# Reordering the heads' stage of a hybrid decoder step: first chain, samples' value rows, S5 factors, S5 outputs, sums and page scores

### What is the reference?

```python
def _sb_block(q_blk, q_pos, k, v, k_pos, sb_bias):
    z = jnp.einsum('bqhd,bkhd->bhqk', q_blk.astype(jnp.float32), k.astype(jnp.float32)) / math.sqrt(SB_HEAD_DIM)
    z = z + sb_bias.astype(jnp.float32)[None, :, None, None]
    causal = k_pos[None, :] < q_pos[:, None]
    log_not_beta = jnp.where(causal, -jax.nn.softplus(z), 0.0)
    after = lax.cumsum(log_not_beta, axis=3, reverse=True) - log_not_beta
    a = jnp.where(causal, jnp.exp(jax.nn.log_sigmoid(z) + after), 0.0)
    return jnp.einsum('bhqk,bkhd->bqhd', a, v.astype(jnp.float32)).astype(v.dtype)
...
    y = jnp.einsum('gpn,btgn->btgp', cmat, hs).real + d_skip.astype(jnp.float32).reshape(SSM_GROUPS, SSM_GROUP) * ug
```

### What was edited?

`soft(0)` now comes ahead of reading the second half of the values on ScalarE; for that the samples' value rows of the last value block are multiplied first and have a semaphore of their own. The third S5 output factor, `output_gain(2)`, moves from ahead of the clamp of head 0 to among the key blocks, and the S5 outputs wait for each factor by itself. The first S5 output goes ahead of the scores of head 1. Each of the others, the samples' output, the memory sums and the two halves of the page scores are placed after the `cumulate` of one head; the last prompt output is cut in two. `memory_sums` writes the bank of the head outputs. On ScalarE each extra operation stands between the exponential of head h and the softplus of head h + 2, on VectorE between the clamp of a head and its split. The matrix products and their number stay.

```diff
@@ value_block @@
+                def tail():
+                    for j in range(4):
+                        kt = 4 * part + j
+                        ins = wide_three(aux[0:NS, 3, 2 * P * pair:2 * P * (pair + 1)],
+                                         (h_hi[:, kt, TP:T], h_lo[:, kt, TP:T]), weight(n, j, 2 * P),
+                                         kt == 0 and pair == 0, kt == KT - 1)
+                    return ins
+
+                if n == N_V + 3:
+                    second_half(n)
+                    tail().then_inc(vtail_done, 1)
...
-            def ssm_out_prompt(a):
-
-                if a == 0:
-                    pe.wait_ge(vtail_read, 1)
-                    pe.wait_ge(states_done, 4)
-                    pe.wait_ge(q_built, CH)
-                    pe.wait_ge(mt_built, 1)
-                if a >= 2:
-                    pe.wait_ge(y_read, a - 1)
+            def ssm_out_prompt(a, steps=range(CH)):
+
+                if steps[0] == 0:
+                    if a == 0:
+                        pe.wait_ge(vtail_read, 1)
+                        pe.wait_ge(states_done, 4)
+                        pe.wait_ge(mt_built, 1)
+                    if a == 1:
+                        pe.wait_ge(evacuated, 16)
+                    if a >= 2:
+                        pe.wait_ge(y_read, a - 1)
                 bank = y_bank(a)
-                for i in range(CH):
+                for i in steps:
+                    if a == 0:
+                        pe.wait_ge(q_built, i + 1)
                     for q in range(4):
                         k = 4 * a + q
                         pe.matmul(bank[group(q), P * i:P * (i + 1)], mt[:, k, group(i)], u2[:, k, :],
...
+                if steps[-1] == CH - 1:
+                    ins.then_inc(y_done, 1)
 
@@ values @@
+                if pair == 1:
+                    pe.wait_ge(root_done, 2)
@@ -972,38 +989,58 @@
             def memory_sums():
 
                 pe.wait_ge(acc_added, 4)
-                pe.wait_ge(y_read, AT + 1)
-                pe.matmul(pj[:, 3, 0:MT], ones, acc[:, 0:MT], start=True, stop=False)
-                pe.matmul(pj[:, 3, 0:MT], ones, acc[:, MT:2 * MT], start=False, stop=True).then_inc(stats_done, 1)
+                pe.wait_ge(o_read, 1)
+                pe.matmul(o_bank[:, 0:MT], ones, acc[:, 0:MT], start=True, stop=False)
+                pe.matmul(o_bank[:, 0:MT], ones, acc[:, MT:2 * MT], start=False, stop=True).then_inc(stats_done, 1)
 
             pe.wait_ge(never_built, 1)
             pe.wait_ge(consts_rounded, 1)
+            def decode_pages(first, last):
+                if first == 0:
+                    pe.wait_ge(y_read, AT + 1)
+                    pe.wait_ge(qdz_ready, 1)
+                for n in range(first, last):
+                    decode_scores(n)
+
             scores(0)
             value_block(N_V + 3)
+            ssm_out_prompt(0)
             scores(1)
-            ssm_out_prompt(0)
+
+            cumulate(0)
             ssm_out_prompt(1)
-            for h in range(HEADS + 1):
-                if h < HEADS:
-                    cumulate(h)
-                if h == HEADS - 1:
-                    turn_decode()
-                if h >= 2 and h % 2 == 0:
-                    values(h // 2 - 1)
-                if h < 2:
-                    ssm_out_prompt(h + 2)
-                if h == 2:
-                    ssm_out_samples()
-                if h == 3:
-                    memory_sums()
-                if h + 2 < HEADS:
-                    scores(h + 2)
-                if h in (4, 5):
-                    if h == 4:
-                        pe.wait_ge(root_done, 2)
-                        pe.wait_ge(qdz_ready, 1)
-                    for n in range(8 * (h - 4), 8 * (h - 3)):
-                        decode_scores(n)
+            scores(2)
+
+            cumulate(1)
+            ssm_out_prompt(2)
+            scores(3)
+
+            cumulate(2)
+            values(0)
+            ssm_out_prompt(3, range(0, 1))
+            scores(4)
+
+            cumulate(3)
+            ssm_out_prompt(3, range(1, CH))
+            memory_sums()
+            scores(5)
+
+            cumulate(4)
+            values(1)
+            ssm_out_samples()
+            scores(6)
+
+            cumulate(5)
+            decode_pages(0, 8)
+            scores(7)
+
+            cumulate(6)
+            values(2)
+            decode_pages(8, NS * PAGES)
+
+            cumulate(7)
+            turn_decode()
+            values(3)
 
@@ -1391,42 +1428,41 @@
                     act.wait_ge(m_scaled, kt + 1)
                     nc.scalar.activation(m_hi[:, kt, :], memx[:, kt, :], ACT.Copy).then_inc(m_hi_done, 1)
 
+            act.wait_ge(q_built, CH - 1)
+            act.wait_ge(vtail_done, 1)
+            nc.scalar.activation(vs, aux[0:NS, 3, :], ACT.Copy, scale=rinv_col[0:NS, 4:5]).then_inc(vtail_read, 1)
             soft(0)
-            act.wait_ge(q_built, CH)
-            act.wait_ge(block_done, N_V + 4)
-            nc.scalar.activation(vs, aux[0:NS, 3, :], ACT.Copy, scale=rinv_col[0:NS, 4:5]).then_inc(vtail_read, 1)
             read_values(1)
             high(17)
+            read_y(0)
             act.wait_ge(mem_loaded, 16)
             act.wait_ge(vs_done, 1)
             square_memory(0)
             square_memory(1)
-            read_y(0)
             soft(1)
-            read_y(1)
             for h in range(HEADS):
                 act.wait_ge(cum_done, h + 1)
                 for src, run in spans(h):
                     ins = nc.scalar.activation(run, src, ACT.Exp, bias=col("sb_bias", h))
                 ins.then_inc(a_exp, 1)
                 if h < 2:
+                    read_y(h + 1)
                     square_memory(h + 2)
                 if h == 3:
-                    root(1, rinv_m, pj[:, 3, 0:MT], D)
+                    read_y(3)
+                    root(1, rinv_m, o_bank[:, 0:MT], D)
+                if h == 4:
+                    act.wait_ge(y_done, AT + 1)
+                    nc.scalar.activation(yT[:, :, TP:T], pj[:, 3, 0:AT * NS].rearrange("p (a b) -> p a b", a=AT),
+                                         ACT.Copy).then_inc(y_read, 1)
+                if h == 5:
+                    high_memory(0, 4)
+                if h + 2 < HEADS:
+                    soft(h + 2)
                 if h == 6:
                     act.wait_ge(dscore_pg, NS * PAGES)
                     nc.scalar.activation(dq[:, :], pj[:, 3, 0:PAGES * P], ACT.Copy).then_inc(dq_copied, 1)
-                    high_memory(0, 4)
-                if h == 7:
                     high_memory(4, 8)
-                if h + 2 < HEADS:
-                    soft(h + 2)
-                if h < 2:
-                    read_y(h + 2)
-                if h == 2:
-                    act.wait_ge(y_done, AT + 1)
-                    nc.scalar.activation(yT[:, :, TP:T], pj[:, 3, 0:AT * NS].rearrange("p (a b) -> p a b", a=AT),
-                                         ACT.Copy).then_inc(y_read, 1)
 
             act.wait_ge(dz_ready, 1)
             order.done(nc.scalar.activation(dz[:, 1, :], dz[:, 1, :], ACT.Exp))
@@ order of VectorE @@
             add_skip()
             project_read(N_K)
+            output_gain(2)
             low(10)
...
-            output_gain(2)
...
             cap_scores(0)
             output_gain(3)
-            add_square(0, True, 2 * MT)
-            cap_scores(1)
             for h in range(HEADS):
-                if h >= 2:
+                if h >= 1:
                     cap_scores(h)
-                dve.wait_ge(soft_log, h + 1)
-                for src, run in spans(h):
-                    ins = stt(out=run, in0=src, scalar=col("sb_bias", h), in1=run, op0=ALU.add, op1=ALU.max)
-                ins.then_inc(soft_done, 1)
-                dve.wait_ge(soft_done, h + 1)
-                nc.vector.tensor_copy(sp_hi(h), sp[:, h % 4, :]).then_inc(sp_hi_done, 1)
-                dve.wait_ge(sp_hi_done, h + 1)
-                tt(sp_lo[:, h % 4, :], sp[:, h % 4, :], sp_hi(h).bitcast(F32), ALU.subtract).then_inc(sp_split, 1)
-                if h < 3:
-                    add_square(h + 1, False, 2 * MT)
-                if h >= 3 and h % 2 == 1:
-                    read_pair((h - 3) // 2)
+                if h == 1:
+                    add_square(0, True, 2 * MT)
+                    add_square(1, False, 2 * MT)
+                if h in (2, 3):
+                    add_square(h, False, 2 * MT)
                 if h == 4:
                     dve.wait_ge(consts_rounded, 1)
                     nc.vector.tensor_reduce(hmask[:, :], ident.rearrange("p (m h) -> p h m", h=HEADS), AX.X, ALU.add)
@@ -1937,7 +1965,16 @@
                     scale_memory(4, 8)
                 if h == 7:
                     split_memory(0, 4)
-
+                dve.wait_ge(soft_log, h + 1)
+                for src, run in spans(h):
+                    ins = stt(out=run, in0=src, scalar=col("sb_bias", h), in1=run, op0=ALU.add, op1=ALU.max)
```

(25 more changed lines are left out.)

### What did one profiled run look like?

One profiled execution on the slowest core, in us unless ns is written; L12 is line 12 of the kernel. 1 busy time (PEld: TensorE's weight loads), 2 busy tenths in 40 slices (PEclk: granted clock), 3 DMA queues, 4 the chain that ended last, 5 costly groups with the idle time before them and its releaser, 6 DMA issues.

```text
span 928.7 us, 17749 instructions
## 1 busy us (share of the span) xinstructions
PE 868.4 (94%) x7422; PEld 811.5 (87%) x7422; DVE 464.5 (50%) x660; ACT 334.1 (36%) x491; POOL 310.0 (33%) x241
## 2 busy tenths in 40 slices
PE   5999897989977899899899999999999999999996
PEld 5989896867776889799559989999999999999996
DVE  5979777666513743511233465555566666201013
ACT  6553314443733432321332443333333333322231
POOL 4100002000144665344003534444444444445450
PEclk9999998987989999999999999999999999999999
DMA  8221203233325348521841223222232322232322
GB/s 308 70 70 46 70 24 148 88 92 91 93 89 182 109 137 326 201 81 57 331 167 48 92 73 107 92 91 92 91 92 91 92 91 92 92 112 94 97 69 92
DMA packets 30457, 103.97 MB, mean 112 GB/s; under 512 B 3866, under 2 KB 6170, under 8 KB 27954
## 3 DMA queue, kind: packets, MB, share of 16 engines
q1 hardware_dynamic: 30386, 102.91, 33.1%
HBM read 96.28 MB, written 6.71 MB: 111 GB/s over the span
## 4 chain that ended last, share of the span: by engine, by line
PE 70%; issue 11%; DVE 7%; POOL 5%; DMA 3%; ACT 3%; SPq 1%; POOLq 0%; DVEq 0%; ACTq 0%
PE pj L624 19%; PE pj L626 19%; PE pj L625 19%; POOL w_lo L586 4%; DMA w_raw<-in 3%; DVE h_lo L1591 2%; PE pj L1175 2%; PE aux L1106 2%; PE aux L702 1%; PE aux L714 1%; PE aux L765 1%; PE pj L898 1%; DMA caches<-in 1%; SPq L557 1%; PE pj L1137 1%
## 5 line engine op out<-in xcount | busy, mean ns | idle before, releaser
L586 POOL TENSOR_TENSOR w_lo<-w_raw,w_hi 128x512 fp32r<-128x512 f32 x224 | 301.0, 1365 | 563.2 <-ACT w_hi L1246 563.2
L624 PE MATMUL pj<-h_hi,w_hi 128*128 128x260 f32 x1312 | 376.7, 287 | 16.4 <-POOL w_lo L586 10.2
L626 PE MATMUL pj<-h_hi,w_lo 128*128 128x260 f32 x1312 | 372.2, 284 | 0.0
L625 PE MATMUL pj<-h_lo,w_hi 128*128 128x260 f32 x1312 | 371.4, 283 | 0.0
L624 PEld LDWEIGHTS pj<-h_hi,w_hi 128*128 128x128 f32 x1312 | 248.8, 190 | 19.6 <-POOL w_lo L586 12.5
L1246 ACT ACTIVATE w_hi<-w_raw 128x1024 fp32r<-128x1024 f32 x125 | 132.0, 1056 | 339.7 <-PE pj L626 305.1
L625 PEld LDWEIGHTS pj<-h_lo,w_hi 128*128 128x128 f32 x1312 | 248.5, 189 | 0.5
L626 PEld LDWEIGHTS pj<-h_hi,w_lo 128*128 128x128 f32 x1312 | 248.6, 189 | 0.0
L626 PE MATMUL pj<-a_hi,w_lo 128*128 128x260 f32 x336 | 95.1, 283 | 0.0
L624 PE MATMUL pj<-a_hi,w_hi 128*128 128x260 f32 x336 | 95.0, 283 | 0.0
L625 PE MATMUL pj<-a_lo,w_hi 128*128 128x260 f32 x336 | 95.0, 283 | 0.0
(11 more groups left out here) (373 smaller groups left out, 1237.5 us busy)
## 6 DMA issues: line engine op xcount, KB each, us to landing
w_raw<-in SPq DMA_DIRECT2D x126, 512.0 KB, 3.5
caches<-in SPq DMA_DIRECT2D x14, 1024.0 KB, 12.4
kpg<-in SPq DMA_DIRECT2D x16, 256.0 KB, 3.0
vpg<-in SPq DMA_DIRECT2D x16, 256.0 KB, 3.0
x<-in SPq DMA_DIRECT2D x4, 520.0 KB, 7.8
out<-x SPq DMA_DIRECT2D x16, 130.0 KB, 1.9
out<-kT SPq DMA_DIRECT2D x1, 1040.0 KB
far<-in SPq DMA_DIRECT2D x1, 1024.0 KB, 4.9
```

The costliest lines, as they stand in the source:

```text
L586: nc.gpsimd.tensor_tensor(lo[:, part], w_raw[:, n % 4, part], hi[:, part].bitcast(F32), ALU.subtract).then_inc(lo_done, 1)
L624: pe.matmul(out, s_hi, m_hi_, start=first, stop=False)
L625: pe.matmul(out, s_hi, m_lo_, start=False, stop=False)
L626: ins = pe.matmul(out, s_lo, m_hi_, start=False, stop=last)
```

### How fast was the old version?

| | |
|---|---|
| time, median of 3 (range) | 928.23 us (927.63 to 929.48) |
| the profiled execution's own time | 930.51 us |
| its span | 928.7 us |
| TensorE matmul busy | 868.4 us (94%) |
| VectorE, ScalarE, GpSimd busy | 464.5, 334.1, 310.0 us |
| scores of head 0 on TensorE start | 143.53 us |
| clamp of head 7 on VectorE starts | 231.64 us |
| exponential of head 7 on ScalarE starts | 243.19 us (1.48 us long) |
| TensorE idle before scores of heads 1, 3, 7 | 4.87, 1.22, 1.83 us |
| TensorE idle before the memory sums | 1.86 us |
| granted TensorE clock, 153 to 166, 166 to 201, 201 to 215, 215 to 225, 225 to 235 us | 0.62, 0.99, 0.63, 1.00, 0.66 |
| mean busy share of the DMA engines, 199 to 203, 203 to 207, 207 to 211 us | 0.77, 0.73, 0.04 |

### Faster or slower?

Run time went down by 1.3%.

The changed kernel took 916.63 us, the median of four runs (914.40 to 919.72), beside 928.86 us for the kernel before on the same chip (927.63 to 929.85). The ratio is 0.9867, with a 95% interval of 0.9841 to 0.9893: 12.2 us less. In a second session it took 917.23 us beside 930.77 us, ratio 0.9871 (0.9837 to 0.9905).

A forecast was written before the change was run, and what follows sets the result against it. The prediction took the chain of the heads to bound the stage between 143.5 and 247 us, with no engine full. It summed 928.2 - 16 + 5.5 = 917.7, said 917.5 us, range 911.5 to 922.

The forecast's parts named there:

- No engine is full in the stage, the chain sets its end, and TensorE's rest follows: Between 143.5 and 247 us the chain of heads sets the end; what this stage gains or loses reaches the end whole.
- Head 1's scores near 156.2 us at full clock, head 2's clamp near 170 us: Beginning of the heads: scores from 158.55 us at lower clock, clamp from 179.26 us before; 9 us gained.
- The factor fits into VectorE's idle time among the key blocks: Third S5 factor, about 4.1 us, fits into VectorE's 5.93 us of idle time among the key blocks.
- A period of 8.70 us, with ScalarE's copy moved behind the exponential: Clamp 2 to clamp 3: 9.76 us before, 1.06 of it an S5 output copy; with the copy moved, 8.70 us.
- Clamp 7 was forecast near 215 us without the pages: Head 7's clamp on VectorE, at 231.64 us before, would come near 215 us, before counting what the key pages return.
- The pages return 5 to 6 us: Key pages load only after the samples' output; TensorE's wait and the lower clock at head 7 give back 5 to 6 us.
- The scores of head 7 were to stand about 4 us for the pages: TensorE stands before head 7's scores about 4 us beyond its free time: pages take 11.7 us, their scores come after 8.7.
- The scores of head 7 were also to run at the lower clock: After the page wait, head 7's scores on TensorE take 4.63 us against 2.42 us.
- 16 us gained ahead of that return: Gain up to head 7's clamp, from 231.64 us to near 215, before the key pages give any back: 16 us.
- The strongest way to a slower kernel: Both page-score halves wait 11.7 us, clock low through the last three heads: costs about 18 us, ends near 930; slower 0.04.

### Why was the prediction right?

The forecast was 917.5 us, within 911.5 to 922, and 916.63 us was measured. The main cause of the outcome is the new beginning of the heads' stage, that is head 0 carried through ScalarE and VectorE ahead of the second values and of head 1's clamp, the third factor out of the way, and the first S5 output ahead of the scores of head 1. With this beginning alone the kernel took 919.71 us against 929.48, so it is worth 9.8 of the 12 to 13.5 us. With the new placement of the extra work between the heads alone it took 928.36 us, a difference from before that cannot be told from none. What that placement gained on heads 2 to 6, 5.8 us with the old beginning, went back in the main at the key pages: 4.8 us there. With both parts of the change and the wait for the pages taken away, the kernel took 909.38 us, 10.3 us less than with the new beginning alone, so the wait is what kept the placement from paying.

- *No engine is full in the stage, the chain sets its end, and TensorE's rest follows.* Held in the main. The stage ended 8.3 and 10.8 us earlier in two profiled runs, whose spans are 10.8 and 13.3 us shorter. The other 2.5 us came behind the stage, where nothing was edited. From the first products of the memory keys to the end it took 681.7 us before, 679.2 and 679.1 us in the two runs, 679.3 us with the new beginning alone and 677.2 us with the new placement alone. One place of it is a shorter wait for the sum of squares ahead of the memory queries (3.38 us of ScalarE's idle time before, 2.22 after). Why is not settled.
- *Head 1's scores near 156.2 us at full clock, head 2's clamp near 170 us.* They started at 156.86 us and took 2.42 us, and the clamp started at 169.61. Before, VectorE held head 0's split back until it had clamped head 1, and TensorE came to the scores of head 1 after 4.87 us of idle time; the granted clock was 0.62 around them. Both are gone: the split starts at 154.94 us instead of 165.86, and the granted clock is 1.00. The forecast named the low clock, the values and the factors, and not VectorE's order. Moving the third factor is only a part: with it put back alone, clamp 2 came 2.7 us later.
- *The factor fits into VectorE's idle time among the key blocks.* Held: 2.04 us stayed idle.
- *A period of 8.70 us, with ScalarE's copy moved behind the exponential.* The steps were 8.85, 8.99, 8.84 and 9.28 us; ahead of the second and the fourth VectorE also copied a pair of heads' outputs (0.68 us each). Clamp 7 was forecast near 215 us without the pages; with the wait taken away it started at 214.54. Here two slips met: clamp 2 at 170 us and five periods of 8.70 us make 213.5 us, not 215, and the real periods were a little longer than 8.70.
- *The pages return 5 to 6 us.* The mechanism held and its size was too small; this is the term that was mis-sized. The scores of head 7 were to stand about 4 us for the pages: they started at 215.13 us against 211.49 without the wait, 3.6 us. The working behind the 4 us was loose: it set 11.7 us from the samples' output to the last page against 8.7 us from it to the page scores, which leaves 3.0. Measured were 12.4 us (202.2 to 214.55) and 5.8 us (202.2 to 208.02). The scores of head 7 were also to run at the lower clock: 4.63 us and 1.11 for the mask products, against 2.42 and 0.66, 2.7 us. The prediction counted nothing of the low clock behind them. It stayed low through part of the cumulated sums of head 6 in one run, and through all of them and the values behind them in the other, so that the exponential of head 7 came 6.3 and 8.75 us later than without the wait. In whole time the return is 7.3 to 9.5 us, from the medians (916.63 - 909.38) to the ratios (0.9871 - 0.9769, of 929.5).
- *16 us gained ahead of that return.* This was too small by about as much: 20.1 us were measured without the wait (929.48 - 909.38), of which 17.1 at the end of the stage (229.94 against 247.02 us). The two errors cancelled, so that the sum came out within 1 us is luck; its terms were off by about 2 to 4 us each.

That a wait for data costs twice, once as idle time and once as a low clock behind it, is what "TensorE: Matmul & The Clock Gate" of the Trainium skill describes in its section "HAM oscillation — how this bites in real kernels": a kernel that waits for each slice of data starts each next piece throttled. The traces agree: TensorE was busy 1.96 us out of 4 while waiting, then came a granted clock of 0.50, and with the wait filled by products it was 1.00 throughout.

The strongest way to a slower kernel, both halves of the page scores waiting in full, did not come about: the loads of the second half are issued as the first pages are scored, and by the time TensorE was back (229.93 us) all eight had landed.

### What carries over to other kernels?

When a chain of several engines sets the time of a stage, look at its first link: an order that makes the first piece wait for the second shifts the whole chain. Here mending it was worth 9.8 us, where the spacing behind it, as it stood, was worth none that can be told from noise. Spacing the extras evenly pays only if none has a load hung behind another; count the issues (here eight, 8.5 us) and the landing of the last one (2.9 to 4.2 us in the two runs) from the operation that frees their place to the one that reads them, before moving either. "DMA: Bandwidth & Descriptors" of the Trainium skill says in "Rules for kernel authors" to issue early and wait late. Here the placement alone moved the wait to within 5 us of the first issue, and 4.8 of the 5.8 us that it had won went back there.

### What did the runs show of the hardware that was not expected?

The length of a low-clock stretch behind the same wait differed between two profiled runs of the same kernel. Both started the scores of head 7 at nearly the same time (215.13 and 215.16 us) and at a granted clock of 0.50. The clock was back at 1.00 from 230 us in one run and from 224 us in the other. The stage ended 2.4 us apart (238.68 and 236.27 us), as far apart as their times (919.72 and 917.20 us). The length of one idle gap did not tell whether the clock fell. Without the wait for the pages, 1.38 us of idle time ahead of the scores of head 7 left it at 1.00. In the kernel before, 1.83 us ahead of the scores of head 7 was followed by products partly at the lower clock (3.72 against 2.42 us), and 1.86 us ahead of the memory sums by scores of 4.63 us. But with the new beginning alone a gap of 1.88 us ahead of the same sums left the granted clock at 1.00, and the scores behind it took 2.42 us:

```profile
194.64 0.67 PE L991 MATMUL pj<-acc,consts 128*128 128x256 f32 x2 [1.88 <-ACT near L1450]
```

Why the two differ is open.
